# Three rotating PSUM banks for the key units, one bank for turned weights, and a new order of VectorE's work beside them

### Which function is being tuned?

```python
proj = n @ w_in                                  # q_f k_f v_f f_logit q_d k_d v_d
qf = rms_norm(heads(qf), fox_q_gain); kf = rms_norm(heads(kf), fox_k_gain)
cf = lax.cumsum(jax.nn.log_sigmoid(f_logit + b_f), axis=1).transpose(0, 2, 1)
qd, kd = halves(qd, diff_q_gain), halves(kd, diff_k_gain)     # RMS norm of each half
logit = qf @ kf.T * fox_scale + cf[..., None] - cf[:, :, None, :]
o_f = softmax(where(frame_causal, logit, NEG_INF)) @ vf
smap = lambda q, k: softmax(where(chunk_causal, q @ k.T * diff_scale + bias, NEG_INF))
o_d = (smap(qd1, kd1) - lam * smap(qd2, kd2)) @ vd
o_d = rms_norm(o_d, diff_sub_gain) * (1.0 - lambda_init)
h = h + concatenate([o_f, o_d]) @ w_out
h = h + peer(rms_norm(h, peer_norm), w_query, sub_keys, expert_in, expert_out)
```

### What was edited?

- Key units and late value units rotate over banks 4, 5, 3 instead of 4, 5; turned weights have bank 2 alone, so each turn waits for the copy of the one before.
- The four per-pair copies of fox outputs on VectorE become one, behind the first differential key split. VectorE computes the maxima of fox pair 2 before it copies out the turned weights of pair 1, takes key norm 3 before the weights of pair 2, and does all splits of the queries before the differential pairs.
- ScalarE takes query inverse before key inverse 1, and one broadcast copy of the own columns of the forget sums replaces two copies on VectorE. TensorE turns the queries after chunk 4 of key unit 2, not after chunk 7.
- Forget products of a chunk run one value chunk later. The two high products of a differential pair precede its two low ones.
- The load of w_query 1 is issued ahead of that of sub_keys.

```diff
@@ -315,7 +315,8 @@
         QYT_BANK, Y_BANKS, GATE_BANKS, PLE_BANK = 6, (7, 4), (0, 1), 6
-        S_BANKS, PT_BANK, PROJ_BANK, MEAN_BANK, O_BANK = (0, 1), 2, 4, 6, 7
+        S_BANKS, PT_BANK, PROJ_BANKS, MEAN_BANK, O_BANK = (0, 1), 2, (4, 5, 3), 6, 7
+        SUB_BANK = 4
         F_BANK, Q_BANK, C_BANK, QT_BANK = 0, 1, 0, 7
@@ -336,6 +337,10 @@
             return n if n < PAIRS else PAIRS + 2 * (n - PAIRS) + g
+
+        def proj_bank(u):
+
+            return PROJ_BANKS[(u - K_UNIT) % 3]
@@ -449,11 +454,11 @@
-                sp.wait_ge(k_mean, 2 * PAIRS)
-                sp.dma_start(sk[:].rearrange("p k s c n -> p (k s c n)"), sub_keys).then_inc(sk_in, 16)
                 low_made(sp, BLOCKS - 1)
...
                 sp.dma_start(w_query1[:].rearrange("p c s n -> p (c s n)"), w_query[1]).then_inc(wquery_in[1], 16)
+                sp.wait_ge(k_mean, 2 * PAIRS)
+                sp.dma_start(sk[:].rearrange("p k s c n -> p (k s c n)"), sub_keys).then_inc(sk_in, 16)
@@ -596,18 +601,18 @@
-                    own = banks[:, PROJ_BANK + u % 2, :]
+                    own = banks[:, proj_bank(u), :]
                     if u < VD_UNIT:
...
                     if c == 0:
-                        if u < K_UNIT + 2:
-                            pe.wait_ge(v_out, u - K_UNIT + 1)
-                        elif u - 2 < VD_UNIT:
-                            pe.wait_ge(k_ready, u - 2 - K_UNIT + 1)
+                        if u < K_UNIT + 3:
+                            pe.wait_ge(v_out, (1, 2, TILES)[u - K_UNIT])
+                        elif u - 3 < VD_UNIT:
+                            pe.wait_ge(k_ready, u - 3 - K_UNIT + 1)
                         else:
-                            pe.wait_ge(v_out, u - 2 - 2 * PAIRS + 1)
+                            pe.wait_ge(v_out, u - 3 - 2 * PAIRS + 1)
                     pe.wait_ge(lo_made, b - K_BLOCK + 1)
@@ -655,6 +660,7 @@
                             pe.wait_ge(c_moved, 3)
+                            pe.wait_ge(c_low, 1)
                             pe.wait_ge(q_ready, 6)
@@ -665,18 +671,19 @@
                     for g in range(2):
-                        s = slice(g * HEAD, (g + 1) * HEAD)
                         pe.wait_ge(k_low_rows, 2 * m + g + 1)
...
                                          stop=False)
+                    for g in range(2):
+                        s = slice(g * HEAD, (g + 1) * HEAD)
                         nc.tensor.matmul(banks[:, S_BANKS[g], :], q_low[s, m, :], k_parts[s, g, :], start=False,
...
-                    if n >= 2:
-                        pe.wait_ge(pT_ready, n - 1)
+                    if n:
+                        pe.wait_ge(pT_ready, n)
                     else:
@@ -685,10 +692,10 @@
                             if n < PAIRS:
-                                t = nc.tensor.transpose(banks[:, PT_BANK + n % 2, i * P:(i + 1) * P], weights_of, ident)
+                                t = nc.tensor.transpose(banks[:, PT_BANK, i * P:(i + 1) * P], weights_of, ident)
                             else:
                                 out_at = i * P + g * OWN
-                                t = nc.tensor.matmul(banks[:, PT_BANK + n % 2, out_at:out_at + OWN], weights_of,
+                                t = nc.tensor.matmul(banks[:, PT_BANK, out_at:out_at + OWN], weights_of,
                                                      diag[:, s % 2, :], start=True, stop=True)
@@ -715,7 +722,7 @@
                     if i == 0:
-                        pe.wait_ge(o_out, PAIRS)
+                        pe.wait_ge(o_out, 1)
                     for n in range(PAIRS, 2 * PAIRS):
@@ -745,7 +752,7 @@
-                    pe.wait_ge(c_ready, 4)
+                    pe.wait_ge(c_ready, 1)
                     nc.tensor.matmul(banks[:, C_BANK, 0:HEADS], own_c[:].rearrange("g a t -> g (a t)"),
@@ -760,8 +767,8 @@
                 after(K_UNIT + 2, 3, key_means, 1)
-                after(K_UNIT + 2, 7, own_forget)
-                after(K_UNIT + 2, 7, turn_queries)
+                after(K_UNIT + 2, 3, own_forget)
+                after(K_UNIT + 2, 4, turn_queries)
                 for n, (score_at, turn_at, values_at) in enumerate(FOX_AT):
@@ -779,7 +786,9 @@
                     value_chunk(c)
-                    forget_chunk(c)
+                    if c:
+                        forget_chunk(c - 1)
+                forget_chunk(CHUNKS - 1)
                 for u in range(K_UNIT, UNITS):
@@ -1036,12 +1045,18 @@
+                def own_forget_copies():
+
+                    act.wait_ge(f_step, 7)
+                    nc.scalar.copy(own_c[:], fz[:, 2, SEQ - 1:OWN_AT - 1:-1].unsqueeze(1).to_broadcast(
+                        [HEADS, 2, OWN])).then_inc(c_ready, 1)
+
                 def key_squares(n):
...
                     for squares in (k_sq, k_hi):
-                        nc.scalar.activation(squares[:], banks[:, PROJ_BANK + n % 2, :], ACT.Square).then_inc(k_squared, 1)
+                        nc.scalar.activation(squares[:], banks[:, proj_bank(K_UNIT + n), :], ACT.Square).then_inc(k_squared, 1)
@@ -1073,12 +1088,13 @@
                         high_part(b)
+                    if n == 0:
+                        own_forget_copies()
                     if n == 1:
                         query_squares()
+                        query_inverse()
                     if n < 2 * PAIRS:
                         key_inverse(n)
-                    if n == 1:
-                        query_inverse()
                     if n == 2:
@@ -1195,7 +1211,7 @@
                         dve.wait_ge(o_done, PAIRS)
-                    bank = PROJ_BANK + u % 2 if t >= TILES else VF_BANKS[t]
+                    bank = proj_bank(u) if t >= TILES else VF_BANKS[t]
                     nc.vector.tensor_scalar(v_sb[:, t % TILES, :], banks[:, bank, :], rstd[:, t % TILES:t % TILES + 1],
@@ -1289,13 +1305,11 @@
                 dve.wait_ge(f_step, 7)
-                nc.vector.tensor_scalar(c_rows[0:HEADS], fz[:, 2, :], -1.0, None, ALU.mult).then_inc(c_ready, 1)
-                dve.wait_ge(c_ready, 1)
+                nc.vector.tensor_scalar(c_rows[0:HEADS], fz[:, 2, :], -1.0, None, ALU.mult).then_inc(c_high, 1)
+                dve.wait_ge(c_high, 1)
                 nc.vector.scalar_tensor_tensor(out=c_rows[LOW_AT:LOW_AT + HEADS], in0=fz[:, 2, :], scalar=-1.0,
                                                in1=c_rows[0:HEADS].bitcast(F32), op0=ALU.mult,
-                                               op1=ALU.subtract).then_inc(c_ready, 1)
-                for half in range(2):
-                    nc.vector.tensor_copy(own_c[:, half, :], fz[:, 2, SEQ - 1:OWN_AT - 1:-1]).then_inc(c_ready, 1)
+                                               op1=ALU.subtract).then_inc(c_low, 1)
@@ -1349,7 +1363,7 @@
                         dve.wait_ge(s_done, n - 1)
-                    nc.vector.tensor_tensor(kT[:, n % 2, :], banks[:, PROJ_BANK + n % 2, :], k_ri[:],
+                    nc.vector.tensor_tensor(kT[:, n % 2, :], banks[:, proj_bank(K_UNIT + n), :], k_ri[:],
                                             ALU.mult).then_inc(k_ready, 1)
@@ -1432,11 +1446,12 @@
                     nc.vector.tensor_copy(pT[:, n % PAIRS].rearrange("p i t -> p (i t)"),
-                                          banks[:, PT_BANK + n % 2, :]).then_inc(pT_ready, 1)
-
-                def fox_out(n):
-                    dve.wait_ge(o_done, n + 1)
-                    nc.vector.tensor_copy(oT[:, n, :], banks[:, O_BANK, n * OWN:(n + 1) * OWN]).then_inc(o_out, 1)
+                                          banks[:, PT_BANK, :]).then_inc(pT_ready, 1)
+
+                def fox_out():
+                    dve.wait_ge(o_done, PAIRS)
+                    nc.vector.tensor_copy(oT[:, 0:PAIRS, :].rearrange("p n t -> p (n t)"),
+                                          banks[:, O_BANK, 0:PAIRS * OWN]).then_inc(o_out, 1)
@@ -1451,16 +1466,14 @@
                 weights_out(0)
-                fox_out(0)
-                weights_out(1)
                 split_queries(0)
                 score_max(2, 0)
+                weights_out(1)
+                key_norm(3)
                 weight_diag(2, 0)
-                key_norm(3)
-                fox_out(1)
+                split_queries(1)
                 weights_out(2)
-                split_queries(1)
-                fox_out(2)
+                split_queries(2)
                 for n in range(PAIRS, 2 * PAIRS + 1):
@@ -1473,12 +1486,10 @@
                         weights_out(n - 1)
-                        if n <= PAIRS:
-                            fox_out(n - 1)
-                    if n == PAIRS:
-                        split_queries(2)
                     if PAIRS <= n < 2 * PAIRS:
                         key_low_rows(n)
+                    if n == PAIRS:
+                        fox_out()
                 for t in range(1, TILES):
```

(6 more changed lines are left out.)

### What did one profiled run look like?

How to read it: one execution, slowest core, us unless ns; L and a number is a source line. 1 busy time by engine, 2 the same in 40 slices (tenths; PEclk the granted TensorE clock), 3 DMA queues, 4 the chain that set the end, 5 groups by cost and what they waited for, 6 DMA issues and landing times.

```text
span 398.8 us, 5013 instructions; the slowest of 8 cores (394.0 to 398.8 us)
## 1 busy us (share of the span) xinstructions
PE 272.3 (68%) x1882; PEld 148.9 (37%) x1882; DVE 212.2 (53%) x562; ACT 104.5 (26%) x230; POOL 122.9 (31%) x101
## 2 busy tenths in 40 slices
PE   6899999896979999998847246532434333333646
PEld 5688737463647778654421011100101000000322
DVE  2623894533465662019299894469645544444452
ACT  3561543313546520111151121112114000000023
POOL 3003272433244500005317536241534633331000
PEclk9988998996989999999855555555555555555898
DMA  7999497753411099898999999999999999999950
GB/s 165 311 323 342 139 257 227 250 158 95 133 38 53 7 293 330 265 308 289 297 330 343 345 335 348 339 342 347 325 329 348 344 336 343 338 322 347 334 191 28
DMA packets 20503, 105.62 MB, mean 265 GB/s; under 512 B 2752, under 2 KB 4328, under 8 KB 11776
## 3 DMA queue, kind: packets, MB, share of 16 engines
q0 software_dynamic: 9360, 67.11, 49.8%
q1 hardware_dynamic: 11120, 38.20, 31.1%
HBM read 105.03 MB, written 0.27 MB: 264 GB/s over the span
## 4 chain that ended last, share of the span: by engine, by line
PE 42%; DMA 41%; issue 6%; DVE 6%; POOL 3%; ACT 2%; SPq 1%; POOLq 0%; DVEq 0%; ACTq 0%
DMA query_ring<-in_experts,idx 18%; DMA turned_ring<-in_experts,idx 14%; DMA turned_ring<-in_experts,idx_parts 7%; PE banks L794 6%; PE banks L555 5%; PE banks L615 4%; PE banks L616 3%; PE banks L617 3%; PE banks L621 2%; DMA x_raw<-in_x_t 2%; PE banks L631 2%; PE banks L623 2%; PE banks L622 2%; PE banks L691 2%; PE banks L954 2%
## 5 line engine op out<-in xcount | busy, mean ns | idle before, releaser
L528 POOL DMA_INDIRECT first_ring<-in_experts,idx x30 | 36.6, 1221 | 95.0 <-DVE idx L1592 46.5
L954 PE MATMUL banks<-first_ring,spread 128*32 128x256 f32 x240 | 31.6, 618 | 44.5 <-DVE spread L1654 44.4
L1644 DVE CUSTOM_DVE_ANT_0 first_ring<-x_dup,first_ring 128x1024 f32<-128x1024 f32 x30 | 36.6, 1223 | 27.1 <-DMA first_ring<-in_experts,idx 27.1
L491 POOL TENSOR_TENSOR w_lo<-w_raw,w_hi 128x1024 fp32r<-128x1024 f32 x12 | 28.9, 2419 | 69.8 <-ACT w_hi L973 69.8
L1133 ACT ACTIVATE act_z<-z 128x1 f32<-128x1 f32 x64 | 12.8, 203 | 130.9 <-DVE z L1644 130.8
L954 PE MATMUL banks<-turned_ring,spread 128*32 128x256 f32 x192 | 24.2, 593 | 32.0 <-DVE spread L1654 32.0
L1644 DVE CUSTOM_DVE_ANT_0 turned_ring<-x_dup,turned_ring 128x1024 f32<-128x1024 f32 x24 | 29.4, 1226 | 25.9 <-DMA turned_ring<-in_experts,idx 25.3
L528 POOL DMA_INDIRECT turned_ring<-in_experts,idx x23 | 25.8, 1123 | 29.5 <-PE banks L954 21.4
L954 PEld LDWEIGHTS banks<-first_ring,spread 128*32 128x32 f32 x240 | 5.9, 138 | 68.0 <-DVE spread L1654 67.3
L615 PE MATMUL banks<-nT_hi,w_hi 128*128 128x512 f32 x64 | 28.7, 448 | 1.4 <-DVE kT L1352 1.4
L954 PE MATMUL banks<-query_ring,spread 128*32 128x256 f32 x80 | 10.8, 634 | 26.5 <-DVE spread L1654 26.5
(11 more groups left out here) (237 smaller groups left out, 537.9 us busy)
## 6 DMA issues: line engine op xcount, KB each, us to landing
w_raw<-in_w_blocks SPq DMA_DIRECT2D x15, 512.0 KB, 8.9
wq_sb<-in_w_q SPq DMA_DIRECT2D x4, 1024.0 KB, 12.3
w_o<-in_w_out SPq DMA_DIRECT2D x4, 1024.0 KB, 10.8
w_query<-in_w_query SPq DMA_DIRECT2D x2, 2048.0 KB, 12.5
w_query_late<-in_w_query SPq DMA_DIRECT2D x2, 2048.0 KB, 14.1
x_sb<-in_x SPq DMA_DIRECT2D x4, 512.0 KB, 11.5
x_raw<-in_x_t SPq DMA_DIRECT2D x3, 512.0 KB, 9.7
w_g_first<-in_w_gate SPq DMA_DIRECT2D x1, 1536.0 KB, 9.0
```

The lines of the kernel that those rows point to most:

```text
L491: nc.gpsimd.tensor_tensor(w_lo[:, s, :], w_raw[:, b % RAW_RING, :], w_hi[:, s, :].bitcast(F32), ALU.subtract).then_inc(lo_made, 1)
L528: nc.gpsimd.indirect_dma_start(out=gathered_rows(j, 0, 2 * D), out_offset=None, in_=experts, in_offset=bass.IndirectOffsetOnAxis(ap=idx[:, ...
L954: t = nc.tensor.matmul(banks[quarter(r), Y_BANKS[j // GROUP_PICKS], 0:QUARTER_D], spread[:, j % 2, :], gathered_rows(j, D + r * QUARTER_D, ...
L1644: nc.vector.tensor_tensor_reduce(out=rows_in, in0=x_dup[j // GROUP_PICKS][:], in1=rows_in, scale=1.0, scalar=0.0, op0=ALU.mult, op1=ALU.ad ...
```

### What were the times without the change?

| what | value |
|---|---|
| median of 3 runs | 398.95 us (398.31 to 399.58) |
| the profiled execution | 400.63 us; span of its slowest core (core 1) 398.8 us |
| spans of the cores | 394.0 to 398.8 us |
| busy in the span | PE 272.3 us (68%), DVE 212.2 (53%), ACT 104.5 (26%), POOL 122.9 (31%) |
| moved by DMA | 105.62 MB, mean 265 GB/s |
| chain that ended last | PE 42%, DMA 41%, issue 6%, DVE 6%, POOL 3%, ACT 2% |

### What was expected?

TensorE was taken as the bound from about 13 to 166 us. Waits 7.2, clock 2.0 and grouping 0.3, less 1.0 for loads and gathers, gave 8.5 us faster: 390.5 us, range 387 to 395.

### Faster or slower?

The kernel now needs 2.3% less time.

| | before | after |
|---|---|---|
| median | 398.63 us (397.78 to 399.58, 4 runs) | 389.9 us (389.34 to 390.59, 4 runs) |
| the profiled execution | 400.63 us, span 398.8 us | 389.34 us, span 387.5 us (core 7) |
| spans of the cores | 394.0 to 398.8 us | 381.4 to 387.5 us |

The ratio is 0.9768, 95% interval 0.9741 to 0.9795; the medians alone, 8.7 us apart, give 0.978. The profiled execution of before lay 2.0 us over its median and that of after 0.6 us under, so the two traces differ by more (11.3 us) than the kernels do. Executions that fell in a slower state of the chip are left out throughout; with VectorE's old order put back one execution is left and with the grouping undone two, too few for an interval.

What follows compares the result with a forecast made beforehand.

Steps and rivals of the forecast that it cites:

- The prediction's reading: Fox stage: VectorE stood 6.28 us for the first fox outputs while pair 2's scores were ready, making its weights late.
- Waits taken away: TensorE's traced waits, 8.7 us together before the change: 7.2 us of them counted as gain.
- the five waits: TensorE's: split forget weights 1.56, spread queries 1.15, fox pair 2 weights 2.27, key norm 3 1.38, first low rows 2.37 us.
- The step that gave the banks a part: Key units: with a third bank none needs the norm of two units before; key norm 3 wait 1.38 us.
- The clock: TensorE's low clock behind the long waits, at 96 to 106 us and after 112 us: about 2 us comes back.
- The term with the wrong sign: Grouped high products of the differential pairs: perhaps 0.3 us of gain.
- the 1.5 us that it left for remaining waits: Weights 2 behind key norm 3 and the ScalarE chain ahead of the low rows leave some 1.5 us.
- The earlier queries: Queries inverted and turned earlier, against TensorE's wait of 1.15 us for the spread queries.
- What the rest swallowed: After the mixer: the rest should move with it, less 1 us of gain that loads and gathers swallow.
- The way to the other side: Weight turns wait for the copy out of one bank; TensorE waits 2 to 3 us at low clock: 401 us.

### Why was the prediction right, and which of its terms were off?

**The forecast and what came.** 390.5 us was forecast, 8.5 us faster than the 398.95 us known then, and 389.9 us was measured, ratio 0.9768 (interval 0.9741 to 0.9795). The direction, the size and the main mechanism were right. The closeness of the sum is partly luck. The waits, the clock and what the rest swallows were set 0.8, 0.9 and 1.0 us too low in gain, the grouping was given 0.3 us of gain where it costs about 2.2 us, and these errors nearly cancel.

**The main cause** is the new order of VectorE's list in the fox stage. With that order alone on the old kernel, everything else untouched, the time went to 0.9788 of before (interval 0.9726 to 0.9849), 8.5 us of the 398.63 us before; the whole change has 0.9768. The stage from the first fox score to the first differential score shortened from 39.8 to 31.3 us with the order alone and to 31.2 us with the whole change. With the old order put back into the changed kernel, the stage took 36.2 us and TensorE's waits of 2.28 us for the weights of pair 2 and 2.49 us for the first low key rows came back. The prediction's reading was that VectorE stood 6.3 us in its list for the first fox outputs, which nobody needed yet, while the scores of pair 2 sat ready. The runs bear it out, with one correction: those scores were ready for 4.5 of the 6.3 us. Before (core 1), their last product on TensorE ended at 83.31 us and VectorE came to their maxima 6.1 us later:

```profile
82.81 0.50 PE L661 MATMUL banks<-c_rows,head_hot 40*128 40x512 f32 x1
```

```profile
89.42 0.69 DVE L1402 CUSTOM_DVE_ANT_0 p_sb<-banks,f_mask 128x512 f32<-128x512 f32 x1
```

After (core 7) it came to them 1.5 us later:

```profile
78.65 0.50 PE L667 MATMUL banks<-c_rows,head_hot 40*128 40x512 f32 x1
```

```profile
80.69 0.69 DVE L1416 CUSTOM_DVE_ANT_0 p_sb<-banks,f_mask 128x512 f32<-128x512 f32 x1
```

With the old order put back VectorE stood 6.1 us before that copy again. How much of the 8.5 us belongs to the copy and how much to the other moves of the list was not tried.

**Waits taken away: forecast 7.2 of 8.7 us, measured 8.0.** Four of the five waits went entirely and the fifth, for the weights of pair 2 that now stand behind key norm 3, went from 2.27 to 0.70 us. New waits came too: 1.8 to 3.7 us in the differential pairs, told below, and, on four of eight cores, 0.6 to 1.8 us for GpSimd's low parts of the weights at the first key units. Core 1 of the kernel after, waits of TensorE:

```profile
PE banks L620 <- POOL w_lo L496: 1.8, 2, 1.5
```

The wait for the split forget weights (1.56 us on core 1 before) was none to 2.5 us by core. Whether the new place of the forget products exchanges it for the new waits at the key units is open: on the second chip, with the forget products in the old place and only VectorE's order new, three of eight cores had waits for GpSimd too. The median stage from the first value product to the turned means shortened by 1.5 us on the first chip, and by 0.2 to 0.5 us between runs with and without the new place on the second. The clock has a part in the 1.5 us: core 1 before was granted 0.81 from 21 to 40 us, core 7 after only from 19 to 26 us. That part was not tried alone, so its worth stays open between these.

**The step that gave the banks a part was wrong for this kernel.** The prediction said that TensorE's wait of 1.38 us for key norm 3 goes because a third bank lifts the dependence of a key unit on the norm of two units before. The bank does lift it, but the new order computes that norm early enough for two banks: with the banks put back the kernel took 0.978 of before (interval 0.9724 to 0.9836) and the wait did not return. Only beside the old order can the third bank have a value, at most 3.6 us of that stage by the runs (39.8 against 36.2 us, and the second kernel had the other parts of the change too). The two parts remove the same wait, and one is enough. This is also why undoing one part at a time understates a cause: the order alone shortened that stage by 8.5 us, and taking it out of the whole change cost only 5.0.

**The clock: forecast 2 us, measured 2.9 us in the first stretch and nothing in the second.** Before, the granted clock averaged 0.84 over the 18 us behind the waits for the weights of pair 2 and for key norm 3, 2.9 us lost by that number (0.16 of 18); after, it was 1.00 over the same work. Products of 512 columns started 0.42 us apart right behind those waits and 0.23 us apart elsewhere, the levels of 1.2 and 2.4 GHz. In the second stretch, the differential pairs, the clock averaged 0.96 both times: the old wait of 2.37 us and its slow products went, but new waits with slow products behind them came. These come from the grouping: with it undone the clock was 1.00 over the 43 us from the first differential score on, so about 1.6 us (0.04 of 40) would have come back as well.

**The term with the wrong sign is the grouping of the high products.** It was put at 0.3 us of gain. With grouping undone in the changed kernel, the stage of the differential pairs (from the first of their scores to the first product of the expert queries) took 60.3 us on the median core instead of 63.1 in the whole change on the same chip, the mixer ended 2.2 us sooner (158.93 against 161.12 us), and the two executions that count took 389.33 and 391.27 us beside a median of 392.51 us. The stage, seen on all eight cores, is the firmer evidence; two executions alone would prove little. The grouping is also why the whole change is hardly ahead of the new order alone, though its fox scores start about 1 us sooner: the new order alone has no grouping, and 60.3 us in this stage. The grouping does save TensorE time: the four products of a pair and the start of the next work span 0.98 us grouped and 1.62 us alternating, 0.6 us a pair. But TensorE then asks for the turned weights and VectorE for the low key rows that much sooner, while GpSimd is still at its low parts of the value weights (4.73 us for two). VectorE's two instructions for the low key rows take 3.61 us instead of 1.4 to 1.8, and in the whole change on the first chip TensorE waits 3.7 us over two pairs on five of eight cores and 1.8 us over one pair on the other three. This is a gain on one engine turned into a collision of two others. The wait moved from the first differential pair to the second and third, which the prediction did not see: of the 1.5 us that it left for remaining waits, 0.70 us stands where it said, behind key norm 3, and none before the first low key rows.

**The earlier queries** were worth the wait of 1.15 us that they were to remove: with their part undone it was back at 1.15 us and the stage from the turned means to the first fox score 1.1 to 1.5 us longer, too little to show in the time beside its interval (0.977, 0.9713 to 0.9828).

**What the rest swallowed: forecast 1.0 us.** In the two profiled executions the mixer ended 11.0 us earlier on the median core (172.25 to 161.26 us), and the whole execution was 11.3 us shorter (400.63 to 389.34 us; before lay 2.0 us over its median, after 0.6 us under). So the rest follows the mixer nearly one to one, and the term was too big. The order of the two loads shows no effect: from the start of the expert queries to the end the kernel took 226.2 us with sub_keys first and 225.8 to 226.5 us with the query weights first, on one chip. It was not tried alone.

**The way to the other side**, that turns of weights out of a single bank make TensorE wait, did not happen: no wait for a copy out of that bank appears in the trace, and with two banks the stages were the same. What differs is the wait for the weights of pair 2, 0.65 to 0.70 us with one bank and 0.50 to 0.57 us with two.

### What carries over to other kernels?

Look in a fixed list of instructions for one that waits long for a result which nobody needs soon, and see what stands ready behind it: here the new order of such a list, which had stood 6.3 us before a copy of 0.2 us, brought nearly all that the change gained. When two parts of a change remove the same wait, run one alone on the old kernel as well as undoing it in the new one, since each answer by itself misleads. And when TensorE is made faster between two meetings with VectorE, look what GpSimd does at the earlier time.

### What did the runs show of the hardware?

VectorE and GpSimd held each other up here when both worked from SBUF. VectorE's subtraction of 64 partitions by 512 from two SBUF tensors takes 0.69 us alone and up to 1.85 us when it starts while GpSimd subtracts two SBUF tensors; a VectorE instruction with one input in PSUM and one in SBUF (key norm, 0.69 us at 106.37 us) ran at its usual time beside the same GpSimd work. A cast of the query parts, 0.43 us each, took 3.26 us for two beside GpSimd, and the two copies of 64 elements by 8 partitions of the kernel before took 1.30 and 2.41 us. No wait of TensorE ends on these by the traces; the long cast did put off the maxima of pair 2 (80.69 us, behind the cast) and may have its part in the wait of 0.70 us that is left, which was not tried. Whoever is first goes through: with the grouping undone it was GpSimd's instruction that grew, from 1.27 to 1.71 us. The Trainium skill, "SBUF — State Buffer", section "Who interferes with whom", says that VectorE with two SBUF inputs contends with a GpSimd instruction that reads SBUF, that the holder keeps the shared ports for its whole instruction, and that the order of issue decides who waits; the traces agree, with the 0.69 and 1.85 us, and the 1.27 and 1.71 us.

TensorE starts products later when they alternate between a contraction over 128 rows and one over 64: in the kernel before, at full clock, the four products of a pair and the next work behind them started 0.33, 0.43, 0.43 and 0.43 us apart, where products over 128 rows start 0.23 us apart. Grouped, the second high product starts 0.23 us behind the first. And the two low products, one over rows 0 to 63 and one over rows 64 to 127, then run at the same time: both together took 0.49 us after (core 7), as long as one of them before (core 1).

```profile
99.95 0.49 PE L679 MATMUL banks<-k_parts,q_low 64*128 64x512 f32 x2
```

```profile
124.75 0.50 PE L672 MATMUL banks<-k_parts,q_low 64*128 64x512 f32 x1
```

By these starts, of the 0.64 us that the grouping saves in a pair 0.20 us come from the second high product, which starts 0.23 instead of 0.43 us behind the one before it, and 0.43 us from the low product that no longer takes time of its own.
